# Branch B's values as channel x token for two heads side by side

## The chip, the core and the metric

One program on one core of a Trainium2 chip. The metric is the device time of one execution in microseconds, the median of several runs; smaller is better. Another number, the span, is the time from the first to the last instruction of the one execution that was profiled.

## The reference, cut to what matters

One layer over 256 tokens of 1024 channels, all in float32: a projection, three token mixers (A, B, C), gates, an output projection, and then a mixture of 32 experts. Branch B is chunked attention with 8 heads of 64 channels:

```
def one_chunk(c):
    ...
    s = jnp.einsum('blhd,bkhd->bhlk', qc, kc).astype(jnp.float32) * scale + bias
    s = jnp.where((start + kpos) >= 0, s, NEG)
    p = jax.nn.softmax(s, axis=-1).astype(v.dtype)
    return jnp.einsum('bhlk,bkhd->blhd', p, vc)
...
y = g[..., 0, :] * (ha @ w_br[0]) + g[..., 1, :] * (hb @ w_br[1]) + g[..., 2, :] * (hc @ w_br[2])
```

With 256 tokens, tokens 0 to 127 see only keys 0 to 127, and tokens 128 to 255 see all 256 keys. A head's weights are therefore three blocks of 128x128. The product that follows, `hb @ w_br[1]`, contracts over channels, so it needs branch B's values with channels on partitions.

## The kernel before, in words

The work of TensorE is written out by hand in slots `i` = 0, 1, 2, ... Each slot has up to two parts. The second part is one piece of the input projection (`PIECES`, 33 of them, slots 0 to 32). From slot 21 on the pieces are those of the gates: 16 float32 products of a 128x128 tile with 256 moving columns (line 1501). The first part, `unit_steps`, belongs to the 16 units of attention work (`UNITS`: 4 heads of A, 4 of C, 8 of B). Unit `u` begins in slot 12 + u and is worked on in four slots in a row, so that in one slot four units stand at four steps:

- slot 12 + u: scores (line 1392). For branch B the scores of two heads are computed together in the slot of the even unit, in 64-row tiles side by side. VectorE adds the bias and takes the maximum (line 998), ScalarE takes the exponential with its row sum (line 836), VectorE the reciprocal `rc` of the sums (line 1061) and signals `p_ready`.
- one slot later: TensorE transposes the three blocks of weights into `turn_ps` (line 1409), and ScalarE copies them to `PT[0]` (line 797) when the product of the unit before has read it.
- two slots later: TensorE computes token x channel values in `value_ps` (lines 1421 to 1423), with the turned weights as the 128x128 tile and the values as the moving columns, 64 of them for B. For B, VectorE scales the result by `rc` into `hx` (line 1027) and signals `hx_ready`.
- three slots later: where the unit is in `turned` (every unit of A and C, every second of B) TensorE transposes the two token blocks into `outT_ps` (line 1431) and ScalarE copies them to `branchT` (line 822).

The units of B are 8 to 15, so their scores stand in slots 20 to 27, their transposes in 21 to 28, their products in 22 to 29, and the transposes of the results in slots 24, 26, 28 and 30. An even slot from 22 on holds the product of an even head; the pair is complete in the odd slot. In slot 28 ScalarE also loads a table (line 786) and takes the sigmoid of seven gates (line 790) ahead of its other work.

After the last slot come 12 pieces of the branch products (line 1524), the output projection, routing, and 16 passes over the experts (lines 478, 531 and 549), whose weights SP loads into a ring of buffers as the places come free. Line 478 computes two experts side by side: 64 tokens each, as two tiles of 128 rows x 64 columns that write the two partition halves of one PSUM bank. SP's loads for experts 3 onwards wait in its queue behind the waits on branch-stage pieces (line 632), on `pv_done`, `sc_read` and `hx_ready`.

Of the kernel before, what the change touches and what calls it, by code (L numbers as in the profile page):

```python
# [25 lines left out]
ALU = mybir.AluOpType  # L26
# [5 lines left out]
P = 128  # L32
SEQ, D = 256, 1024
# [112 lines left out]
def build_hybrid_layer(nc, x, norm1_g, w_in, a_conv_w, a_conv_b, a_gate_bias, a_out_norm_g,  # L146
# [4 lines left out]
    with ctx:  # L151
# [57 lines left out]
        yT = mid[:, 6144:8192].rearrange("p (k t) -> p k t", t=SEQ)  # L209
        S1 = [work[:, 2048 + 384 * n:2432 + 384 * n] for n in range(2)]  # L210
        S2 = [work[:, 2816 + 384 * n:3200 + 384 * n] for n in range(2)]
        PT = [work[:, 3584:3968]]
        hx = [work[:, 3968 + 256 * n:4224 + 256 * n].rearrange("p (t c) -> p t c", t=TT) for n in range(2)]
        squares = work[:, 4480:4608]

# [160 lines left out]
        IG = [p[0] for p in PIECES].index("igate")  # L376
        turned = [u for u, (br, h) in enumerate(UNITS) if br != "B" or h % 2]
        normed = [u for u, (br, h) in enumerate(UNITS) if br != "B"]

        def freed(i):  # L380

# [235 lines left out]
        with nc.Block() as block:  # L617
            @block.sync
            def _(sp):
                for t in range(TT):  # L620
                    sp.dma_start(xs[:, t, :], x[0, P * t:P * t + P, :]).then_inc(x_in[t], 16)
                for n, key in enumerate(blocks[:-1]):
                    if n >= 2:
                        sp.wait_ge(piece_done, last_piece[n - 2] + 1)
                    src_ap, k = block_source(key)
                    if n == 0:

                        sp.dma_start(block_sb(n, k)[:, :, 0:SEQ], src_ap[:, :, 0:SEQ]).then_inc(half_in, 16)
                        sp.dma_start(block_sb(n, k)[:, :, SEQ:], src_ap[:, :, SEQ:]).then_inc(block_in[n % 2], 16)
                        load_rest(sp)  # L630
                        continue
                    sp.dma_start(block_sb(n, k), src_ap).then_inc(block_in[n % 2], 16)
                    if n == 1:
                        load_tables(sp)
                    if n == 3:
                        for j in range(3):
                            load_chunk(sp, j)
                    if n == n_in + 2:

                        sp.wait_ge(pv_done, NU)  # L640
                        sp.wait_ge(sc_read, NU)
                        src_ap, k = block_source(blocks[-1])
                        sp.dma_start(block_sb(n_in + 4, k), src_ap).then_inc(last_block_in, 16)
                        sp.wait_ge(hx_ready, NU)
                        for j in range(3, 6):
                            load_chunk(sp, j)

# [87 lines left out]
            def _(act):  # L735
# [33 lines left out]
                for i in range(NP + DRAIN + 1):  # L769
# [23 lines left out]
                    if u is not None:  # L793
                        act.wait_ge(tp_done, u + 1)
                        if u >= 1:
                            act.wait_ge(pv_done, u)
                        act.copy(PT[0], turn_ps[:, 0:384]).then_inc(pt_ready, 1)

                    u = unit_in_slot(i, 2)
                    if u is not None and UNITS[u][0] != "B":  # L800
# [16 lines left out]
                    u = unit_in_slot(i, 3)  # L817
                    if u is not None and u in turned:
                        br, h = UNITS[u]
                        ch = h // 2 if br == "B" else h  # L820
                        act.wait_ge(xt_done, turned.index(u) + 1)
                        act.copy(branchT[:, BR[br], ch, :], outT_ps[:, 0:SEQ]).then_inc(branch_ready, 1)

                    u = unit_in_slot(i, 0)
                    if u is not None:
# [113 lines left out]
            def _(dve):  # L939
# [18 lines left out]
                for i in range(NP + DRAIN + 1):  # L958
# [55 lines left out]
                            dve.tensor_tensor(mm[z], nm[z][:, 0:2], cum[:, h:8:4], ALU.subtract).then_inc(mx_ready, 1)  # L1014

                    u = unit_in_slot(i, 2)
                    if u is not None:
                        br, h = UNITS[u]
                        q, z = u % 2, u % 3
                        dve.wait_ge(pv_done, u + 1)  # L1020
                        nx = turned.index(u) if u in turned else turned.index(u + 1)
                        if nx >= 2:
                            dve.wait_ge(xt_done, nx - 1)
                        H = hx[nx % 2]
                        if br == "B":
                            for t in range(TT):
                                ins = dve.tensor_scalar(H[:, t, 64 * (h % 2):64 * (h % 2) + 64], value_ps[:, 64 * t:64 * t + 64],
                                                        rc[z][:, t:t + 1], None, ALU.mult)
                                if t:
                                    ins.then_inc(hx_ready, 1)  # L1030
                                else:
                                    ins.then_inc(v_step, 1)
                                    steps += 1
                                    dve.wait_ge(v_step, steps)
                        else:
                            dve.wait_ge(hn_ready, normed.index(u) + 1)
                            if br == "A":
                                dve.wait_ge(outgate_ready, 2)
                                dve.tensor_tensor(rr[z], rsu[z], rc[z][:, 0:2], ALU.mult).then_inc(v_step, 1)
                                steps += 1  # L1040
                                dve.wait_ge(v_step, steps)
                            for t in range(TT):
                                sc_ap = (rr if br == "A" else rsu)[z][:, t:t + 1]
                                g_ap = out_gate[:, t, P * h:P * h + P] if br == "A" else gc08
                                ins = dve.scalar_tensor_tensor(out=H[:, t, :], in0=value_ps[:, P * t:P * t + P], scalar=sc_ap, in1=g_ap,
                                                               op0=ALU.mult, op1=ALU.mult)
                                if t:
                                    ins.then_inc(hx_ready, 1)
                                else:
                                    ins.then_inc(v_step, 1)  # L1050
                                    steps += 1
                                    dve.wait_ge(v_step, steps)

                    u = unit_in_slot(i, 0)
                    if u is not None:
# [2 lines left out]
                        dve.wait_ge(ex_done, u + 1)  # L1058
                        if br != "A":
                            if br == "B":  # L1060
                                dve.reciprocal(rc[z][:, 0:2], sm[z][:, 0:2]).then_inc(p_ready, 1)
                            else:
                                dve.reciprocal(rc[z][:, 0:4], sm[z][:, 0:4]).then_inc(v_step, 1)
                                steps += 1
                                dve.wait_ge(v_step, steps)

                                dve.tensor_scalar(nl[z], rc[z][:, 2:4], neg_lam, None, ALU.mult).then_inc(v_step, 1)
                                steps += 1
                                dve.wait_ge(v_step, steps)
                                for t in range(TT):  # L1070
                                    sa = slice(0, 128) if t == 0 else slice(128, 384)
                                    dve.tensor_scalar(S2[q][:, sa], S2[q][:, sa], nl[z][:, t:t + 1], None, ALU.mult).then_inc(v_step, 1)
                                    steps += 1
                                for t in range(TT):
                                    sa = slice(0, 128) if t == 0 else slice(128, 384)
                                    dve.wait_ge(v_step, steps)
                                    dve.scalar_tensor_tensor(out=S2[q][:, sa], in0=S1[q][:, sa], scalar=rc[z][:, t:t + 1],
                                                             in1=S2[q][:, sa], op0=ALU.mult, op1=ALU.add).then_inc(p_ready if t else v_step, 1)
                                    if not t:
                                        steps += 1  # L1080
# [277 lines left out]
            def _(pe):  # L1358
# [11 lines left out]
                def unit_steps(i):  # L1370
# [38 lines left out]
                            ins = pe.transpose(turn_ps[:, P * j:P * j + P], S[:, P * j:P * j + P], ident)  # L1409
                        ins.then_inc(tp_done, 1)  # L1410
                    u = unit_in_slot(i, 2)
                    if u is not None:
                        br, h = UNITS[u]
                        pe.wait_ge(pt_ready, u + 1)
                        if u >= 1:
                            pe.wait_ge(hx_ready, u)
                        name, dv = dict(A=("av", 128), B=("bv", 64), C=("cv", 128))[br]
                        if h == 0:
                            wait_values(pe, name)
                        v = vals[:, VAL[name], :, dv * h:dv * h + dv]  # L1420
                        pe.matmul(value_ps[:, 0:dv], PT[0][:, 0:128], v[:, 0, :], start=True, stop=True)
                        pe.matmul(value_ps[:, dv:2 * dv], PT[0][:, 128:256], v[:, 0, :], start=True, stop=False)  # L1422
                        pe.matmul(value_ps[:, dv:2 * dv], PT[0][:, 256:384], v[:, 1, :], start=False, stop=True).then_inc(pv_done, 1)  # L1423
                    u = unit_in_slot(i, 3)
                    if u is not None and u in turned:
                        nx = turned.index(u)
                        pe.wait_ge(hx_ready, u + 1)
                        if nx >= 1:
                            pe.wait_ge(branch_ready, nx)
                        for t in range(TT):  # L1430
                            ins = pe.transpose(outT_ps[:, P * t:P * t + P], hx[nx % 2][:, t, :], ident)
                        ins.then_inc(xt_done, 1)

                def input_gates(part):
# [230 lines left out]
```

## Time and profile before

| | us |
|---|---|
| median of 3 runs | 587.33 |
| lowest and highest | 587.29, 587.59 |
| the profiled execution's own time | 586.83 |
| its span | 584.9 |

| engine | busy us | share of the span |
|---|---|---|
| TensorE (PE) | 565.7 | 97% |
| TensorE weight loads (PEld), beside PE | 376.4 | 64% |
| VectorE (DVE) | 138.0 | 24% |
| ScalarE (ACT) | 122.0 | 21% |
| GpSimd (POOL) | 38.1 | 7% |

A busy PE is modelled from pipelined instructions, so its share says that it was occupied, not that it ran at its peak. The chain of work that ended last runs backwards from the last instruction, at each step to what released it, or to the instruction before it on its engine; a line of it covers the time from the end of the step before to the end of its own. In the timeline a line covers the instructions from the first start to the last end, so that lines of TensorE overlap.

### The profile page before, as it was taken

The page shows a single profiled execution, that of the slowest core. Times are in us where ns is not written, and L with a number is a line of the kernel's source. Part 1 is how long each engine was busy: PE and PEld are TensorE (multiplying, and loading weights), DVE is VectorE, ACT ScalarE, POOL GpSimd, SP SyncE. Part 2 cuts the span into 40 slices and gives each one's busy share as a digit, 9 for nine tenths or more (in the row PEclk, how much of TensorE's full clock was granted, in tenths as well). Part 3 has the DMA queues.
Part 4 walks back from the last instruction along what each step waited for, and adds up shares of the span by engine and source line. Part 5 has one row for each costly group of instructions (what it writes and reads, how often), then busy time and mean ns, then how long its engine had stood idle before and what let it go on. Part 6 is the DMA issues. An engine that isn't in the chain of part 4 may idle for free.

```text
span 584.9 us, 8308 instructions
## 1 busy us (share of the span) xinstructions
PE 565.7 (97%) x3290; PEld 376.4 (64%) x3290; DVE 138.0 (24%) x515; ACT 122.0 (21%) x311; POOL 38.1 (7%) x39
## 2 busy tenths in 40 slices
PE   4999999999999999999999999899999999999995
PEld 3885488678856888888887457555444455554441
DVE  2441202234431221000111135311222111112222
ACT  4101212335643222501000125011111111111111
POOL 0011700100110000000033000000000000000000
PEclk9999999999999999999999999899999999999999
DMA  9949444441244322344499915699999999999972
GB/s 276 291 141 381 144 143 145 144 145 53 92 145 143 119 78 94 143 143 145 150 394 406 418 75 211 247 420 421 420 420 420 421 419 422 420 421 421 420 321 75
DMA packets 41461, 150.70 MB, mean 258 GB/s; under 512 B 6300, under 2 KB 8780, under 8 KB 29004
## 3 DMA queue, kind: packets, MB, share of 16 engines
q1 hardware_dynamic: 40640, 149.25, 65.5%
q10 hardware_dynamic: 780, 0.89, 0.5%
q8 instruction: 28, 0.46, 0.3%
q14 instruction: 13, 0.11, 0.1%
HBM read 149.07 MB, written 1.05 MB: 257 GB/s over the span
## 4 chain that ended last, share of the span: by engine, by line
PE 96%; DVE 1%; DMA 1%; ACT 0%; issue 0%; DVEq 0%; ACTq 0%
PE piece L1501 29%; PE score L478 10%; PE sum_ps L478 10%; PE piece L1482 9%; PE piece L1524 7%; PE score L531 5%; PE piece L549 5%; PE piece L1559 5%; PE outT_ps L531 5%; PE score L1392 2%; PE sum_ps L1451 1%; PE turn_ps L1409 1%; DMA cst<-constants_dram 1%; PE piece L1578 1%; PE value_ps L1422 1%; PE value_ps L1423 1%
## 5 line engine op out<-in xcount | busy, mean ns | idle before, releaser
L1501 PE MATMUL piece<-mid,stream 128*128 128x256 f32 x768 | 170.5, 380 | 0.3 <-DVE st L973 0.3
L1501 PEld LDWEIGHTS piece<-mid,stream 128*128 128x128 f32 x768 | 144.4, 190 | 22.1 <-issue 3.1
L1482 PE MATMUL piece<-stream,mid 128*128 128x512 f32 x128 | 57.1, 595 | 0.0
L1524 PE MATMUL piece<-mid,stream 128*128 128x256 f32 x192 | 41.6, 379 | 0.0
L1482 PEld LDWEIGHTS piece<-stream,mid 128*128 128x128 f32 x128 | 23.7, 190 | 26.4 <-issue 26.3
L1524 PEld LDWEIGHTS piece<-mid,stream 128*128 128x128 f32 x192 | 36.5, 190 | 5.0
L478 PE MATMUL sum_ps<-early,work 128*64 128x256 f32 x176 | 32.3, 380 | 0.5 <-DVE work L467 0.5
L549 PE MATMUL piece<-work 64*128 64x512 f32 x60 | 29.7, 615 | 0.3 <-ACT work L540 0.3
L478 PE MATMUL score<-early,work 128*64 128x256 f32 x192 | 25.3, 380 | 0.0
L478 PEld LDWEIGHTS sum_ps<-early,work 128*64 128x64 f32 x176 | 19.6, 137 | 7.1 <-issue 0.8
L467 DVE COPY work<-stream 128x256 f32 x64 | 14.4, 289 | 39.6 <-issue 31.4
L540 ACT COPY work<-score 128x512 f32<-128x512 f32 x16 | 9.4, 585 | 61.2 <-PE score L531 61.2
L478 PE MATMUL sum_ps<-mid,work 128*64 128x256 f32 x96 | 21.5, 381 | 0.0
L478 PEld LDWEIGHTS score<-early,work 128*64 128x64 f32 x192 | 15.6, 137 | 9.0 <-issue 2.5
L878 ACT ACTIVATE gates<-piece 128x512 f32<-128x512 f32 x12 | 7.2, 597 | 64.9 <-PE piece L1501 64.9
L729 POOL TENSOR_TENSOR mid<-mid,work 128x512 f32<-128x512 f32 x8 | 10.1, 1268 | 138.9 <-DVE work L1180 138.9
L478 PE MATMUL sum_ps<-stream,work 128*64 128x256 f32 x80 | 18.1, 381 | 0.0
L508 DVE COPY work<-score 128x256 f32<-128x256 f32 x8 | 3.4, 425 | 62.1 <-PE score L501 62.1
L836 ACT ACTIVATE work<-work,st 128x128 f32<-128x128 f32 (+1 forms) x40 | 17.4, 448 | 2.2 <-DVE st L1014 2.2
L508 DVE COPY work<-sum_ps 128x256 f32<-128x256 f32 x8 | 3.4, 424 | 58.0 <-PE sum_ps L501 58.0
L549 PE MATMUL turn_ps<-work 64*128 64x512 f32 x30 | 16.8, 641 | 0.0
L700 POOL TENSOR_TENSOR early<-work,mid 128x512 f32<-128x512 f32 x8 | 10.1, 1266 | 91.7 <-ACT mid L850 91.7
(265 smaller groups left out, 738.1 us busy)
## 6 DMA issues: line engine op xcount, KB each, us to landing
stream<-in_w_in_dram SPq DMA_DIRECT2D x15, 2048.0 KB, 7.8
early<-in_w_e_up_dram SPq DMA_DIRECT2D x13, 1024.0 KB, 21.2
early<-in_w_e_gate_dram SPq DMA_DIRECT2D x10, 1024.0 KB, 13.6
mid<-in_w_e_down_dram SPq DMA_DIRECT2D x8, 1024.0 KB, 24.5
expert<-in_w_e_gate_dram SPq DMA_DIRECT2D x7, 1024.0 KB, 21.0
early<-in_w_e_down_dram SPq DMA_DIRECT2D x7, 1024.0 KB, 24.6
mid<-in_w_e_up_dram SPq DMA_DIRECT2D x7, 1024.0 KB, 20.6
stream<-in_w_branch_dram SPq DMA_DIRECT2D x3, 2048.0 KB, 7.7
```

Of the source, the lines that this page charges most:

```text
L467: dve.tensor_copy(xw[i][:, :, TWIN * t:TWIN * t + TWIN], xg[:, :, bass.ds(offs[i][t], TWIN)]).then_inc(S["xw_ready"], 1)
L478: ins = pe.matmul(up[WIN * i:WIN * i + WIN, D_EXPERT * part:D_EXPERT * (part + 1)], xw[i][:, k, :], turned_in(places_in[i])[:, k, :], star ...
L531: ins = pe.matmul(down_ps[half][out_at:out_at + TWIN, :], hidT[:, in_at:in_at + TWIN], rows_in(down_in[i])[:, f, 512 * half:512 * half + 5 ...
L549: ins = pe.matmul(acc_ps[t][half][:, :], selT[rows, :], ysb[rows, 512 * half:512 * half + 512], start=first(m), stop=False)
L700: pool.tensor_tensor(qk[:, at:at + 2, :].rearrange("p n t -> p (n t)"), ug[n % 2], rs_w[n % 2], ALU.mult).then_inc(qk_ready, 1)
L729: pool.tensor_tensor(o, o, sq[j % 2], ALU.add).then_inc(y_ready, 1)
L836: last = act.activation(ap, ap, ACT.Exp, bias=nm[z][:, col:col + 1], **kw)
L1392: ins = pe.matmul(ps[:, at:at + seen], q[:, tokens:tokens + 128], k[:, 0:seen], start=True, stop=True)
L1482: ins = pe.matmul(ps[:, :], hT[:, k, P * n:P * n + P], w[:, k, :], start=(k == 0), stop=(k == KD - 1))
L1501: ins = pe.matmul(ps[:, SEQ * half:SEQ * half + SEQ], w[:, k, P * ch:P * ch + P], hT[:, k, :], start=(k == 0), stop=(k == KD - 1))
L1524: ins = pe.matmul(piece_ps[i % 2][:, SEQ * half:SEQ * half + SEQ], w[:, k, P * ch:P * ch + P], branchT[:, BRANCH_ORDER[j // 4], k, :], sta ...
L1559: ins = pe.matmul(piece_ps[i % 2][:, :], yT[:, k, P * t:P * t + P], w[:, k, :], start=(k == 0), stop=(k == KD - 1))
```

## The change

For branch B alone, the weights are divided by their row sums before they are transposed: after the reciprocal VectorE scales the two token blocks of `S1`, 128x128 and 128x256, in place. ScalarE copies the turned weights of the even head to a second buffer `PT[1]`, those of the odd head to `PT[0]`. In the odd slot TensorE then computes the values of both heads as channel x token: the head's values (keys x 64 channels) are the tile, the turned weights are the moving columns, and the two heads write partitions 0 to 63 and 64 to 127 of `value_ps`. Keys 0 to 127 take 256 moving columns, keys 128 to 255 take 128. ScalarE copies `value_ps` straight to `branchT` a slot later. The scaling of the values (line 1027), the products of even slots and the transposes into `outT_ps` are gone for B, and `hx_ready` counts 8 units, not 16, which the SP queue and TensorE's first pair wait for.

```diff
--- before.py
+++ after.py
@@ -209,7 +209,7 @@
         yT = mid[:, 6144:8192].rearrange("p (k t) -> p k t", t=SEQ)
         S1 = [work[:, 2048 + 384 * n:2432 + 384 * n] for n in range(2)]
         S2 = [work[:, 2816 + 384 * n:3200 + 384 * n] for n in range(2)]
-        PT = [work[:, 3584:3968]]
+        PT = [work[:, 3584:3968], work[:, 2816:3200]]
         hx = [work[:, 3968 + 256 * n:4224 + 256 * n].rearrange("p (t c) -> p t c", t=TT) for n in range(2)]
         squares = work[:, 4480:4608]
 
@@ -377,6 +377,10 @@
         turned = [u for u, (br, h) in enumerate(UNITS) if br != "B" or h % 2]
         normed = [u for u, (br, h) in enumerate(UNITS) if br != "B"]
 
+        def turned_weights(u):
+
+            return PT[1 if UNITS[u][0] == "B" and u % 2 == 0 else 0]
+
         def freed(i):
 
             return i // 2 + 1
@@ -641,7 +645,7 @@
                         sp.wait_ge(sc_read, NU)
                         src_ap, k = block_source(blocks[-1])
                         sp.dma_start(block_sb(n_in + 4, k), src_ap).then_inc(last_block_in, 16)
-                        sp.wait_ge(hx_ready, NU)
+                        sp.wait_ge(hx_ready, len(normed))
                         for j in range(3, 6):
                             load_chunk(sp, j)
 
@@ -793,8 +797,8 @@
                     if u is not None:
                         act.wait_ge(tp_done, u + 1)
                         if u >= 1:
-                            act.wait_ge(pv_done, u)
-                        act.copy(PT[0], turn_ps[:, 0:384]).then_inc(pt_ready, 1)
+                            act.wait_ge(pv_done, u - u % 2 if UNITS[u][0] == "B" else u)
+                        act.copy(turned_weights(u), turn_ps[:, 0:384]).then_inc(pt_ready, 1)
 
                     u = unit_in_slot(i, 2)
                     if u is not None and UNITS[u][0] != "B":
@@ -817,9 +821,12 @@
                     u = unit_in_slot(i, 3)
                     if u is not None and u in turned:
                         br, h = UNITS[u]
-                        ch = h // 2 if br == "B" else h
-                        act.wait_ge(xt_done, turned.index(u) + 1)
-                        act.copy(branchT[:, BR[br], ch, :], outT_ps[:, 0:SEQ]).then_inc(branch_ready, 1)
+                        if br == "B":
+                            act.wait_ge(pv_done, u + 1)
+                            act.copy(branchT[:, BR[br], h // 2, :], value_ps[:, 0:SEQ]).then_inc(branch_ready, 1)
+                        else:
+                            act.wait_ge(xt_done, turned.index(u) + 1)
+                            act.copy(branchT[:, BR[br], h, :], outT_ps[:, 0:SEQ]).then_inc(branch_ready, 1)
 
                     u = unit_in_slot(i, 0)
                     if u is not None:
@@ -1014,42 +1021,30 @@
                             dve.tensor_tensor(mm[z], nm[z][:, 0:2], cum[:, h:8:4], ALU.subtract).then_inc(mx_ready, 1)
 
                     u = unit_in_slot(i, 2)
-                    if u is not None:
+                    if u is not None and u in normed:
                         br, h = UNITS[u]
                         q, z = u % 2, u % 3
                         dve.wait_ge(pv_done, u + 1)
-                        nx = turned.index(u) if u in turned else turned.index(u + 1)
-                        if nx >= 2:
-                            dve.wait_ge(xt_done, nx - 1)
-                        H = hx[nx % 2]
-                        if br == "B":
-                            for t in range(TT):
-                                ins = dve.tensor_scalar(H[:, t, 64 * (h % 2):64 * (h % 2) + 64], value_ps[:, 64 * t:64 * t + 64],
-                                                        rc[z][:, t:t + 1], None, ALU.mult)
-                                if t:
-                                    ins.then_inc(hx_ready, 1)
-                                else:
-                                    ins.then_inc(v_step, 1)
-                                    steps += 1
-                                    dve.wait_ge(v_step, steps)
-                        else:
...
@@ -1058,7 +1053,13 @@
                         dve.wait_ge(ex_done, u + 1)
                         if br != "A":
                             if br == "B":
-                                dve.reciprocal(rc[z][:, 0:2], sm[z][:, 0:2]).then_inc(p_ready, 1)
+                                dve.reciprocal(rc[z][:, 0:2], sm[z][:, 0:2]).then_inc(v_step, 1)
+                                steps += 1
+                                dve.wait_ge(v_step, steps)
+                                dve.tensor_scalar(S1[q][:, 0:128], S1[q][:, 0:128], rc[z][:, 0:1], None, ALU.mult).then_inc(v_step, 1)
+                                steps += 1
+                                dve.tensor_scalar(S1[q][:, 128:384], S1[q][:, 128:384], rc[z][:, 1:2], None,
+                                                  ALU.mult).then_inc(p_ready, 1)
                             else:
                                 dve.reciprocal(rc[z][:, 0:4], sm[z][:, 0:4]).then_inc(v_step, 1)
                                 steps += 1
@@ -1409,26 +1410,41 @@
                             ins = pe.transpose(turn_ps[:, P * j:P * j + P], S[:, P * j:P * j + P], ident)
                         ins.then_inc(tp_done, 1)
                     u = unit_in_slot(i, 2)
-                    if u is not None:
+                    if u is not None and UNITS[u][0] != "B":
                         br, h = UNITS[u]
                         pe.wait_ge(pt_ready, u + 1)
                         if u >= 1:
                             pe.wait_ge(hx_ready, u)
-                        name, dv = dict(A=("av", 128), B=("bv", 64), C=("cv", 128))[br]
+                        name, dv = dict(A=("av", 128), C=("cv", 128))[br]
                         if h == 0:
                             wait_values(pe, name)
                         v = vals[:, VAL[name], :, dv * h:dv * h + dv]
                         pe.matmul(value_ps[:, 0:dv], PT[0][:, 0:128], v[:, 0, :], start=True, stop=True)
                         pe.matmul(value_ps[:, dv:2 * dv], PT[0][:, 128:256], v[:, 0, :], start=True, stop=False)
                         pe.matmul(value_ps[:, dv:2 * dv], PT[0][:, 256:384], v[:, 1, :], start=False, stop=True).then_inc(pv_done, 1)
+                    elif u is not None and u % 2:
+
+                        h = UNITS[u][1] - 1
+                        pe.wait_ge(pt_ready, u + 1)
+                        if h == 0:
+                            pe.wait_ge(hx_ready, len(normed))
+                            wait_values(pe, "bv")
+                        else:
+                            pe.wait_ge(branch_ready, turned.index(u))
+                        for keys_of, at in ((0, 0), (1, 128)):
+                            for j in range(2):
+                                v = vals[:, VAL["bv"], keys_of, B_DH * (h + j):B_DH * (h + j) + B_DH]
+                                ins = pe.matmul(value_ps[B_DH * j:B_DH * j + B_DH, at:SEQ], v, turned_weights(u - 1 + j)[:, 2 * at:2 * at + SEQ - at],
+                                                start=(keys_of == 0), stop=(keys_of == 1))
+                                if keys_of:
+                                    ins.then_inc(pv_done, 1)
                     u = unit_in_slot(i, 3)
-                    if u is not None and u in turned:
-                        nx = turned.index(u)
+                    if u is not None and u in normed:
                         pe.wait_ge(hx_ready, u + 1)
-                        if nx >= 1:
-                            pe.wait_ge(branch_ready, nx)
+                        if u >= 1:
+                            pe.wait_ge(branch_ready, u)
                         for t in range(TT):
-                            ins = pe.transpose(outT_ps[:, P * t:P * t + P], hx[nx % 2][:, t, :], ident)
+                            ins = pe.transpose(outT_ps[:, P * t:P * t + P], hx[u % 2][:, t, :], ident)
                         ins.then_inc(xt_done, 1)
 
                 def input_gates(part):
```

TensorE, the odd slot 23 and the even slot 24 as far as its piece, before. `score` are the scores, `turn_ps` the transposed weights, `value_ps` the products, `outT_ps` the transposes of the results, `piece` the gate pieces:

```order
L1409 MATMUL turn_ps<-cst,work 128x128 x3
L1421 MATMUL value_ps<-early,work 128x64
L1422 MATMUL value_ps<-early,work 128x64
L1423 MATMUL value_ps<-early,work 128x64
L1501 MATMUL piece<-mid,stream 128x256 x16
L1392 MATMUL score<-early 128x128 x2
L1392 MATMUL score<-early 128x256 x2
L1409 MATMUL turn_ps<-cst,work 128x128 x3
L1421 MATMUL value_ps<-early,work 128x64
L1422 MATMUL value_ps<-early,work 128x64
L1423 MATMUL value_ps<-early,work 128x64
L1431 MATMUL outT_ps<-cst,work 128x128 x2
```

The same slots of the changed kernel:

```order
L1410 MATMUL turn_ps<-cst,work 128x128 x3
L1437 MATMUL value_ps<-work,early 64x256 x2
L1437 MATMUL value_ps<-work,early 64x128 x2
L1517 MATMUL piece<-mid,stream 128x256 x16
L1393 MATMUL score<-early 128x128 x2
L1393 MATMUL score<-early 128x256 x2
L1410 MATMUL turn_ps<-cst,work 128x128 x3
L1517 MATMUL piece<-mid,stream 128x256 x16
```

The even slot has no product and no transposes of results any more, and the odd slot has the products of two heads, between the transposes and the piece.

VectorE in the odd slot 23, before. Line 998 is the bias with the maximum, line 1008 its negation, line 1061 the reciprocal:

```order
L998 ISA work,st<-score,early 128x128
L998 ISA st 128x1
L998 ISA work,st<-score,early 128x256
L998 ISA st 128x1
L1008 TENSOR_SCALAR st<-st 128x2
L1027 TENSOR_SCALAR work<-value_ps,st 128x64 x2
L1061 RECIPROCAL st<-st 128x2
```

The same place of the changed kernel:

```order
L1005 ISA work,st<-score,early 128x128
L1005 ISA st 128x1
L1005 ISA work,st<-score,early 128x256
L1005 ISA st 128x1
L1015 TENSOR_SCALAR st<-st 128x2
L1056 RECIPROCAL st<-st 128x2
L1059 TENSOR_SCALAR work<-work,st 128x128
L1061 TENSOR_SCALAR work<-work,st 128x256
```

The scalings of the values (line 1027) have left, and behind each reciprocal stand two scalings of weights, which the transposes of the next slot wait for.

## Rows read from the trace of the kernel before

**Rows 1.** The page: busy us of an engine, and the chain's shares by engine.

```profile
PE 565.7 (97%) x3290; PEld 376.4 (64%) x3290; DVE 138.0 (24%) x515; ACT 122.0 (21%) x311; POOL 38.1 (7%) x39
PE 96%; DVE 1%; DMA 1%; ACT 0%; issue 0%; DVEq 0%; ACTq 0%
```

**Rows 2.** Busy time by stage; the first line names the columns.

```profile
core 0: us, PE busy (x) PEld busy (x) DVE busy (x) ACT busy (x) POOL busy (x), PEclk, DMA share, GB/s
190.00:262.00 72.00, 72.00 (x384) 62.91 (x381) 10.64 (x53) 19.93 (x53) 0.00 (x0) 1.00 0.33 117
380.00:585.00 205.00, 197.99 (x1608) 96.90 (x1604) 43.21 (x138) 24.48 (x47) 0.00 (x0) 0.99 0.94 388
```

**Rows 3.** The chain, slots 24 and 25: start us, us, engine, line and records.

```profile
206.62 0.86 PE score L1392 x8
207.48 0.48 PE turn_ps L1409 x3
207.96 0.17 PE value_ps L1421 x2
208.13 0.22 PE value_ps L1422 x2
208.35 0.22 PE value_ps L1423 x2
208.57 0.23 PE outT_ps L1431 x2
208.80 6.91 PE piece L1501 x32
215.71 0.33 PE turn_ps L1409 x3
...
216.66 6.96 PE piece L1501 x32
```

**Rows 4.** TensorE's timeline, expert stage, 32-column tiles, then 64: start, us, operation.

```profile
426.93 0.59 PE L531 MATMUL outT_ps<-stream,work 128*32 128x512 f32 x1
...
427.36 0.59 PE L531 MATMUL outT_ps<-stream,work 128*32 128x512 f32 x1
...
427.90 0.43 PE L478 MATMUL sum_ps<-mid,work 128*64 128x256 f32 x1
427.91 0.43 PE L478 MATMUL sum_ps<-gates,work 128*64 128x256 f32 x1
428.17 0.38 PE L478 MATMUL sum_ps<-mid,work 128*64 128x256 f32 x1
...
428.39 0.38 PE L478 MATMUL sum_ps<-mid,work 128*64 128x256 f32 x1
```

**Rows 5.** All records of line 1422: min/median/max ns, first and last start, forms.

```profile
L1422 PEld LDWEIGHTS value_ps<-early,work x32: 192/192/192, 115.7 to 248.7; 128*128 128x128 f32 x32
L1422 PE MATMUL value_ps<-early,work x32: 275/275/275, 115.8 to 248.8; 128*128 128x128 f32 x16, 128*128 128x64 f32 x16
```

**Rows 6.** VectorE: groups 130 to 180 us (busy us, mean ns), then timeline.

```profile
L1072 DVE TENSOR_SCALAR work<-work,st 128x256 f32<-128x256 f32 x4 | 1.4, 347 | 0.0
L1072 DVE TENSOR_SCALAR work<-work,st 128x128 f32<-128x128 f32 x4 | 1.1, 286 | 0.1
...
201.15 0.17 DVE L1061 RECIPROCAL st<-st 128x2 f32<-128x2 f32 x1 [0.84 <-ACT work L836]
```

**Rows 7.** Timeline of slots 28 and 29, ScalarE, then TensorE.

```profile
241.26 1.28 ACT L786 ACT_TABLE_LOAD   x1
...
246.21 0.46 ACT L797 COPY work<-turn_ps 128x384 f32<-128x384 f32 x1
...
241.62 7.07 PE L1501 MATMUL piece<-mid,stream 128*128 128x256 f32 x32
248.53 0.33 PE L1421 MATMUL value_ps<-early,work 128*128 128x64 f32 x2
```

**Rows 8.** SP's waits: for whom, us in total, times, longest us.

```profile
SPq L632 <- PE piece L1501: 178.8, 12, 19.6
```

More of the change, by code:

```diff
@@ L1020, in _ @@
                         dve.wait_ge(pv_done, u + 1)
-                        nx = turned.index(u) if u in turned else turned.index(u + 1)
-                        if nx >= 2:
-                            dve.wait_ge(xt_done, nx - 1)
-                        H = hx[nx % 2]
-                        if br == "B":
-                            for t in range(TT):
-                                ins = dve.tensor_scalar(H[:, t, 64 * (h % 2):64 * (h % 2) + 64], value_ps[:, 64 * t:64 * t + 64],
-                                                        rc[z][:, t:t + 1], None, ALU.mult)
-                                if t:
-                                    ins.then_inc(hx_ready, 1)
-                                else:
-                                    ins.then_inc(v_step, 1)
-                                    steps += 1
-                                    dve.wait_ge(v_step, steps)
-                        else:
[L1036 to L1039, printed above, removed]
@@ new lines, in _ @@
+                        if u >= 2:
+                            dve.wait_ge(xt_done, u - 1)
+                        H = hx[u % 2]
+                        dve.wait_ge(hn_ready, normed.index(u) + 1)
+                        if br == "A":
+                            dve.wait_ge(outgate_ready, 2)
+                            dve.tensor_tensor(rr[z], rsu[z], rc[z][:, 0:2], ALU.mult).then_inc(v_step, 1)
+                            steps += 1
+                            dve.wait_ge(v_step, steps)
@@ new lines, in _ @@
+                        for t in range(TT):
+                            sc_ap = (rr if br == "A" else rsu)[z][:, t:t + 1]
+                            g_ap = out_gate[:, t, P * h:P * h + P] if br == "A" else gc08
+                            ins = dve.scalar_tensor_tensor(out=H[:, t, :], in0=value_ps[:, P * t:P * t + P], scalar=sc_ap, in1=g_ap,
+                                                           op0=ALU.mult, op1=ALU.mult)
+                            if t:
+                                ins.then_inc(hx_ready, 1)
+                            else:
+                                ins.then_inc(v_step, 1)
@@ L1040, in _ @@
                                 steps += 1
                                 dve.wait_ge(v_step, steps)
[L1042 to L1052, printed above, removed]
@@ L1060, in _ @@
                             if br == "B":
-                                dve.reciprocal(rc[z][:, 0:2], sm[z][:, 0:2]).then_inc(p_ready, 1)
+                                dve.reciprocal(rc[z][:, 0:2], sm[z][:, 0:2]).then_inc(v_step, 1)
+                                steps += 1
+                                dve.wait_ge(v_step, steps)
+                                dve.tensor_scalar(S1[q][:, 0:128], S1[q][:, 0:128], rc[z][:, 0:1], None, ALU.mult).then_inc(v_step, 1)
+                                steps += 1
+                                dve.tensor_scalar(S1[q][:, 128:384], S1[q][:, 128:384], rc[z][:, 1:2], None,
+                                                  ALU.mult).then_inc(p_ready, 1)
                             else:
@@ L1423, in unit_steps @@
                         pe.matmul(value_ps[:, dv:2 * dv], PT[0][:, 256:384], v[:, 1, :], start=False, stop=True).then_inc(pv_done, 1)
+                    elif u is not None and u % 2:
[4 more added lines that the diff above has]
+                            wait_values(pe, "bv")
+                        else:
+                            pe.wait_ge(branch_ready, turned.index(u))
[6 more added lines that the diff above has]
+                                    ins.then_inc(pv_done, 1)
                     u = unit_in_slot(i, 3)
-                    if u is not None and u in turned:
-                        nx = turned.index(u)
+                    if u is not None and u in normed:
                         pe.wait_ge(hx_ready, u + 1)
-                        if nx >= 1:
-                            pe.wait_ge(branch_ready, nx)
+                        if u >= 1:
+                            pe.wait_ge(branch_ready, u)
                         for t in range(TT):
-                            ins = pe.transpose(outT_ps[:, P * t:P * t + P], hx[nx % 2][:, t, :], ident)
+                            ins = pe.transpose(outT_ps[:, P * t:P * t + P], hx[u % 2][:, t, :], ident)
                         ins.then_inc(xt_done, 1)
```

## The prediction

> **What bounds the kernel now.** I read the page first: busy shares, then the chain that ended last. TensorE is busy for 97% of the span and the chain is 96% PE [rows 1]; the reader should see that only TensorE time, or a wait that TensorE did not have before, can move the end. Then the busy table by stage: between 190 and 262 us, the stretch in which branch B's values are computed, TensorE has no idle time at all, the granted clock is 1.00 of full speed, VectorE works 10.6 us of 72 and ScalarE 19.9 [rows 2]. So what TensorE no longer does here is gained, and what VectorE or ScalarE do more is free as long as it is in time. The chain in order of time gives each slot's steps start to end [rows 3], the timeline of the expert stage shows two 64-column tiles running side by side [rows 4], and the rows of one product say what a product of branch B costs [rows 5].
>
> In the rows a float32 product stands as two matmul records, a transpose as one. A 128x256 record takes 6.91/32 = 0.216 us of TensorE (the 32 records of a gate piece, [rows 3]); its printed duration of 380 ns overlaps the next one. I cost everything by the chain's steps, not by durations.
>
> **What the change removes from TensorE.** Per pair of heads two slots are touched. Before, each head has three products with 64 columns moving: in the even slot from 207.96 to 208.57, 0.61 us, in the odd slot from the end of the transposes at 216.04 to 216.66, 0.62 us [rows 3]. With 64 moving columns a record still takes about 0.11 us, the same as for branches A and C with 128 columns, and the weight load beside it is that of a 128x128 tile [rows 5]: the products are paced by their weights, not by what they stream. The two transposes of the finished pair (outT_ps) take 0.23 us more [rows 3]. Together 1.46 us for a pair, 4 pairs: **5.84 us removed**. The first slot's transposes for branch C stay.
>
> **What it adds to TensorE.** Per pair two products of 256 columns and two of 128, each on a tile of 128x64, two tiles beside each other. Row for row this form stands in the expert stage: two records on the two halves of one PSUM bank start 10 ns apart (427.90 and 427.91), and the next step comes 0.22 us after the one before (428.17, 428.39) [rows 4]. So a step of two 256-column records costs 0.216 us and not twice that. The pair needs two steps of 256 columns and two of 128: 2 x 0.216 + 2 x 0.11 = 0.65 us.
>
> Then the change of tile shape, which the removed products did not have. Into 128x64 tiles: from the last step of the shape before (427.36) to the first (427.90) there are 0.54 us, where the step is 0.43 (426.93 to 427.36), so 0.11; and the first step lasts 0.27 (427.90 to 428.17) in place of 0.22, so 0.05: 0.16 us [rows 4]. Back to the full array: the nearest rows are the transposes, which take 0.48 us behind the scores (64-row tiles) and 0.33 us where no other shape came before: 0.15 us [rows 3]. Entry and exit together 0.31 us. The scores bear out the size: eight records with 0.65 us of stream take 0.86 + 0.15 [rows 3], 0.36 more, with weights twice as wide. Sum per pair 0.65 + 0.31 = 0.96 us, **3.84 us added**. Bounds: 0.65 a pair if the drains vanish in what is queued, 1.01 at the scores' price, and 2 x 0.65 + 0.31 = 1.61 if the tiles do not overlap. I take 0.96, since the two entries that I use are rows with the same tile.
>
> Weighed against the Trainium skill, "TensorEngine Tiling (Array Packing)", Tiling Modes, Key Properties: it says that changing the tiling mode drains the TensorE, while tiles of one mode run independently. The rule speaks against this change, which puts a switch in and out into four slots; by the second half of the rule alone the gain would be 3.2 us, by both with the drains that the rows show 2.0 us. The trace agrees with both halves in this kernel.
>
> **What moves on VectorE.** The sixteen scalings of 128x64 values leave (two for each head) and for each head two scalings of weights come, 128x128 and 128x256: 0.29 + 0.35 us by branch C's rows of the same operation and shape [rows 6]. They stand between the reciprocal and the signal for the transposes. In the odd slot the reciprocal ends at 201.15 + 0.17 = 201.32, so the weights would be ready near 201.95; TensorE starts its next transposes at 207.5 [rows 3, 6]. Cover 5.5 us for 0.63; the work that hides it is the gate piece of 6.9 us. In the other slots it is over 4 us. Queued behind on VectorE are only the next head's bias and maximum, whose exponential on ScalarE belongs to a slot that has not begun. If the cover were gone it would cost 8 x 0.63 = 5 us.
>
> **What moves on ScalarE.** The copy of the turned weights waits for a product pair instead of every product; for the first head of a pair it comes some 0.3 us later in its slot, for the second earlier. Behind it stand the copy to branchT, now from value_ps and a slot's length after the product, and the exponentials, all covered by the same piece. The tightest place is slot 28: a table load at 241.26 and seven sigmoids stand ahead of the last copy of turned weights, which starts at 246.21 and takes 0.46: 246.67 [rows 7]. Slot 28 loses its products and transposes, so TensorE would want these weights at 241.62 - 0.84 + 6.91 = 247.7 instead of 248.53 [rows 3, 7]. Cover 1.0 us, against 1.9 before; nothing to pay.
>
> **What moves on the DMA queue.** SP waits for 8 finished normalised units instead of 16, behind two waits of which one is for the last product, and all of it behind a wait for a piece of the branch stage, where this line waits longest [rows 8]. No load starts earlier than its TensorE event allows. All loads of the expert stage hang on events later than slot 30, so that stage, in which the DMA share is 0.94 [rows 2], moves forward as a whole: TensorE and its loads shift by the same amount and the gain isn't given back there.
>
> **Sum.** 3.84 - 5.84 = **-2.0 us**. The profiled execution took 586.83 us (span 584.9 us); it would become 584.8. The median of the three runs is 587.33, 0.5 us above it, so the forecast is 587.33 - 2.0 = 585.3 us. Its own bounds: 1.01 a pair gives 585.5, 0.81 (half of the switches hidden) gives 584.7.
>
> **Rivals.**
> 1. *The switches are hidden.* 0.65 a pair, -0.81 x 4 = -3.2 us: 584.1. Against it: both rows of a switch show it in steady work with all weights in place. Chance 7%.
> 2. *The two tiles run one after the other.* Unlike in the expert stage, each tile has only two products here, and their moving data are two different buffers that ScalarE wrote. 1.61 a pair, +0.15 x 4 = +0.6 us: 587.9, no difference. Against it: the expert stage's tiles also stream two different buffers, and overlap from their first record on [rows 4]. Chance 7%.
> 3. *Every handover between the two tiles drains as a switch does.* Place: the three handovers inside each group of four products. 1.30 + 0.31 + 3 x 0.16 = 2.09 a pair, +0.63 x 4 = +2.5 us: 589.8, slower. It decides from 1.46 + 1.17/4 = 1.75 us a pair on. Against it: handovers 10 ns apart in the expert stage. Chance 3%.
> 4. *A dependency takes the gain*, most likely the sigmoids of slot 28 if they end over 1.0 us later, or the added scalings; the time would lie between 586 and 588. Against it: the covers above. Chance 4%.
> 5. *The expert stage does not move with the rest*, because its DMA share is near full and the order of loads and reads meets differently. Then up to all of the gain is lost: 586.3 to 587.3. Against it: its loads are freed by TensorE's own events. Chance 4%.
>
> **How the numbers follow.** The forecast, 584.6 to 585.7, has 75%. The range takes in rival 1 and the near end of rivals 4 and 5: 584.0 to 586.4. A measurement of this kernel can tell about 0.2%, 1.17 us, from no change: the bounds are 586.16 and 588.50. Faster: forecast, rival 1 and a part of 4 and 5, 0.85; same: rival 2 and most of 4 and 5, 0.11; slower: rival 3 and a rest, 0.04.
>
> **What would show it.** In the profile of the changed kernel: records of value_ps as 128x64 tiles in twos some 10 ns apart; a pair's step in the chain near 0.8 us with about 0.15 us on the step behind it (the sum 0.96); even slots without scores 0.8 us shorter and odd slots 0.35 us longer; no wait of TensorE between 170 and 262 us; the branch-stage pieces starting 2.0 us earlier and the end as well. Records of value_ps one after the other 0.2 us apart would show rival 2 or 3; a wait of TensorE for ScalarE near 247 us rival 4; a branch stage 2 us earlier with an end that is not, rival 5.

## The result, and the profile after

| | kernel before | changed kernel |
|---|---|---|
| median us (11 runs each) | 587.21 | 583.59 |
| lowest and highest | 586.62, 587.62 | 582.74, 585.80 |
| profiled execution, span | 586.83, 584.9 | 583.70, 581.8 |

The ratio is 0.9943, 95% interval 0.9933 to 0.9954: faster by 3.6 us, where 2.0 us were forecast. 583.59 lies below the range of 584.0 to 586.4.

The page of the changed kernel, beside [rows 1], shows nothing of where it came from: TensorE is busy for 97% and carries 96% of the chain, as before.

```profile
PE 562.7 (97%) x3266; PEld 372.6 (64%) x3266; DVE 137.7 (24%) x515; ACT 122.1 (21%) x311; POOL 38.2 (7%) x39
```

The chain of the changed kernel in order of time (start us, us, engine, line, records), which answers to [rows 3]; line 1393 are the scores, 1410 the transposes, 1437 the new products, 1517 the gate pieces, 1540 the branch products, 482 the first product of an expert pass:

```profile
190.16 0.86 PE score L1393 x8
191.01 0.48 PE turn_ps L1410 x3
191.49 0.22 PE outT_ps L1447 x2
191.71 6.91 PE piece L1517 x32
198.62 0.33 PE turn_ps L1410 x3
198.94 0.80 PE value_ps L1437 x8
199.75 7.10 PE piece L1517 x32
206.85 0.86 PE score L1393 x8
207.71 0.48 PE turn_ps L1410 x3
208.18 6.91 PE piece L1517 x32
...
275.66 41.44 PE piece L1540 x192
...
365.72 7.14 PE score L482 x64
```

The same three places of the kernel before:

```profile
189.63 0.86 PE score L1392 x8
...
277.20 41.44 PE piece L1524 x192
...
367.29 8.78 PE score L478 x64
```

Five differences add up to the span's:

| stretch | before | after | difference |
|---|---|---|---|
| start to the scores of slot 22 | 189.63 | 190.16 | +0.53 |
| these scores to the branch products | 87.57 | 85.50 | -2.07 |
| branch products to the first expert pass | 90.09 | 90.06 | -0.03 |
| first expert pass, line 478 (482) | 8.78 | 7.14 | -1.64 |
| its end to the end of the span | 208.83 | 208.94 | +0.11 |

The first is chance: it arises in the first 16 records of a gate piece, which neither kernel changes and which took 3.65 us before and 4.21 us after; over all profiled executions of this case the scores of slot 22 begin up to 1.3 us apart. Without it the profiled pair would differ by 3.63 us, as the medians do (3.62).

```profile
12.48 3.65 PE piece L1501 x16
...
12.45 4.21 PE piece L1517 x16
```

The second is the change, and it is the forecast's 2.0. The fourth is a stage 90 us further on, where no line was touched. Why the same 64 records took 1.64 us less there is told by the busy time by stage (columns as in [rows 2], PEclk is the granted clock). Before:

```profile
364.00:366.00 2.00, 0.99 (x5) 0.69 (x3) 0.87 (x2) 1.68 (x4) 0.00 (x0) 1.00 0.10 12
366.00:368.00 2.00, 0.71 (x4) 0.58 (x6) 1.87 (x15) 0.00 (x0) 0.00 (x0) 0.81 0.89 274
368.00:370.00 2.00, 2.00 (x12) 1.19 (x11) 0.63 (x4) 0.00 (x0) 0.00 (x0) 0.50 0.57 242
370.00:372.00 2.00, 2.00 (x19) 1.34 (x17) 0.00 (x0) 0.00 (x0) 0.00 (x0) 0.84 0.00 0
```

And after:

```profile
364.00:366.00 2.00, 0.28 (x4) 0.27 (x6) 1.50 (x12) 0.31 (x1) 0.00 (x0) 1.00 0.64 201
366.00:368.00 2.00, 2.00 (x22) 1.61 (x20) 1.00 (x9) 0.00 (x0) 0.00 (x0) 1.00 0.81 336
368.00:370.00 2.00, 2.00 (x22) 1.61 (x20) 0.00 (x0) 0.00 (x0) 0.00 (x0) 1.00 0.00 0
```

In both, TensorE waits 2.3 us for VectorE's copies of the tokens (engine waiting, whom for, us in total, times, longest us; before, then after). Before, the granted clock falls to half behind that wait (from 2.4 to 1.2 GHz), and the first 3 us of the pass run at 12 records in 2 us in place of 22. In the changed kernel the same wait of the same length leaves the clock at 1.00.

```profile
PE score L478 <- DVE work L467: 2.3, 1, 2.3
PE score L482 <- DVE work L471: 2.3, 1, 2.3
```

### The profile page after: what moved, and what is told of

It is laid out like the page before. It is cut to its first block, busy times and chain, and to the rows that moved or that the text cites. A ratio compares the mean times of both kernels' runs of the same rounds, so it can differ in the third digit from the quotient of the medians.

```text
span 581.8 us, 8244 instructions
## 1 busy us (share of the span) xinstructions
PE 562.7 (97%) x3266; PEld 372.6 (64%) x3266; DVE 137.7 (24%) x515; ACT 122.1 (21%) x311; POOL 38.2 (7%) x39
## 4 chain that ended last, share of the span: by engine, by line
PE 96%; DVE 1%; DMA 1%; ACT 0%; issue 0%; DVEq 0%; ACTq 0%
PE piece L1517 29%; PE score L482 10%; PE sum_ps L482 10%; PE piece L1498 10%; PE piece L1540 7%; PE score L535 5%; PE piece L553 5%; PE piece L1575 5%; PE outT_ps L535 5%; PE score L1393 2%; PE sum_ps L1467 1%; PE turn_ps L1410 1%; DMA cst<-constants_dram 1%; PE piece L1594 1%; PE score L505 1%; PE value_ps L1437 1%
```

## The experiments

Theory A: 2.0 us of the gain are TensorE work saved in branch B's slots; 1.6 us are the missing drop of the clock, which depends on where the wait falls. Theory B: the second part comes from weight loads that meet TensorE otherwise, and the clock only goes along. In e1, e2 and e5 to e8 one more line `keep_clock(2)` stands in the wait, so that the drop can't disturb the comparison of the rest; both kernels already have such lines ahead of it. `keep_clock(n)` issues n products of 128x512 whose result nobody reads ("filler").

**e1 and e2, filler in the wait.** The same line in both kernels:

```diff
                 gather(1)
+                keep_clock(2)
                 pe.wait_ge(xg_ready_a, KD + 6)
```

The kernel before with it:

> The kernel before with two 128x512 products of filler work (0.86 us each, their result unused) behind the last gather, in the 2.3 us in which TensorE waits for the first expert pass. Theory A (2.0 us of the gain are TensorE work in slots 22 to 30, the other 1.6 us are a drop of the granted clock to half speed behind that wait, which the changed kernel mostly doesn't have): the drop goes here too, the first expert pass takes 7.1 us and not 8.8, the time is about 585.6 us, 1.6 less than before. Theory B (the 1.6 us come from weight loads that meet TensorE earlier, the clock is a companion only): 587.2, no change.

The changed kernel with it:

> The changed kernel with the same two filler products in the same place. Theory A: the median stays within 0.3 us of the changed kernel's 583.6, and the runs near 585.5 (clock 0.995) are gone, since no execution can have the drop. Theory B: 583.6 with the same two kinds of runs. Difference to the kernel before with filler: 2.0 us by A, 3.6 by B.

Measured: 585.26 us (ratio to the kernel before 0.9971, 0.9960 to 0.9982) and 582.83 us (0.9927, 0.9914 to 0.9940). The chain of e1 has the pass at the same place as before, at full speed:

```profile
367.26 7.14 PE score L478 x64
```

The wait left is 0.6 us. So the drop cost the kernel before 1.9 us by the medians (1.64 us in the pass of the profiled pair), and it goes without any other change; Theory B falls. The two filled kernels differ by 2.4 us, with runs that spread over 1.6 and 1.9 us; their chains give the stage itself as 87.58 and 85.51 us, 2.07 apart. e2 lies 0.8 us below the 583.6 of the changed kernel, where at most 0.3 was expected; whether it beats it stays open, as the intervals of the ratios overlap.

**e3, e4, e9, e10, the wait moved.** The changed kernel with no filler in the wait, but 128x256 products ahead of the branch products, 5, 2, 10 and 16 of them, which shift all that follows:

```diff
+                pe.wait_ge(rs_ready, len(norm_pieces))
+                for _ in range(5):
+                    pe.matmul(sum_ps[:, 0:SEQ], ident, c("iota")[:, 0:SEQ], start=True, stop=True)
                 for j in range(12):
                     i, b = NP + j, n_in + j // 4
```

> The changed kernel with five 128x256 products of filler (0.43 us each, 2.16 us) between slot 33 and the branch products, so that all that follows stands where it stood in the kernel before. Theory A, where the drop depends on when the wait comes: the drop is back in most executions, 587.3 us or a little more, the first expert pass 8.8 us. Theory A', where the drop depends on something else that the change took away: no drop, 585.8 us. Theory B: 587.3 too, but with a first pass that is no longer at half clock.

> As the run before with two products of filler, 0.86 us. Theory A: between the two, 584.5 us without the drop and 586.1 with it, a mixture of both likely. Theory A': 584.5 in nearly all. Theory B: a steady 584.8 to 585.2 without half clock.

> The changed kernel with ten filler products (4.3 us) ahead of the branch products: the first expert pass begins near 370.1 us. If the drop comes wherever TensorE's 2.3 us wait comes late enough (as the earlier padded runs have it: none with a pass beginning at 366.6, a drop at 368.6): drop, 583.6 + 4.3 + 1.6 = 589.5. If it depends on where the wait lies in some recurring pattern: no drop is possible, 587.9.

> The same with sixteen filler products (6.9 us): pass from about 372.8 us. Late enough means drop: 583.6 + 6.9 + 1.6 = 592.1. Without a drop 590.5, which would say that the place matters and not lateness.

Only the profiled execution of a kernel shows where its clock fell; the others have a mean granted clock alone, and 0.995 or 0.996 is taken for a drop. It fits: of the 13 profiled executions of this case the two with such a mean have the half clock in the first pass, and the other eleven, at 0.997 or more, do not.

| kernel | first pass from, profiled execution | its length | median us | executions at 0.995 or 0.996 |
|---|---|---|---|---|
| changed | 365.72 | 7.14 | 583.59 | 2 of 11 |
| e4, +0.86 | 366.64 | 7.14 | 584.51 | 0 of 5 |
| before | 367.29 | 8.78 | 587.17 | 35 of 42 |
| e3, +2.16 | 368.60 | 8.83 | 586.83 | 9 of 11 |
| e9, +4.3 | 370.39 | 7.14 | 588.62 | 3 of 10 |
| e10, +6.9 | 372.14 | 7.14 | 591.68 | 2 of 4 |

(The row of before takes the runs made beside e1 to e4, 16 of 18, and beside e5 to e8, 19 of 24, each with a median of 587.17. e9, e10 and e11 ran on another chip, where it had 587.09 and 11 of 14.) With the changed code and the old place, e3, the drop is back, with its records at half pace. Counted from the scores of slot 22 the pass begins 177.75 us later in e3 and 177.66 in the kernel before; the other 1.2 us between 368.60 and 367.29 are chance ahead of these scores.

```profile
368.60 8.83 PE score L482 x64
```
```profile
368.00:370.00 2.00, 1.40 (x14) 1.17 (x16) 1.83 (x16) 0.00 (x0) 0.00 (x0) 0.98 0.94 389
370.00:372.00 2.00, 2.00 (x12) 1.39 (x10) 0.00 (x0) 0.00 (x0) 0.00 (x0) 0.50 0.27 107
```

(Here the clock falls only just before 370 us, over 1 us after the wait has ended and the pass has begun; before, it falls about when the wait ends.)

With 2 us more, e9, it is away again in the profiled execution:

```profile
370.39 7.14 PE score L482 x64
```

So the place sets how often the drop comes, and not what the change took away; nor is it the filler ahead of the branch products, which e4 and e9 have too. With 4 to 11 executions in each row of changed code, the shares are rough. That it would come wherever the wait is late enough, as I had written for e9 and e10, was wrong: at +4.3 us most executions are without it again, and at +6.9 us two of four. What the place is measured against stays open.

**e11, one filler product in the kernel before.**

> The kernel before with one filler product behind the last gather: the wait shrinks from 2.3 to about 1.4 us and begins 0.86 later. If what TensorE has missed by then decides, the drop goes and the time is 585.3 to 585.6; if a wait of 1.4 us at this place is still enough, it stays 587.2.

The line is `keep_clock(1)` in the same place. Measured 585.71 us (0.9971, 0.9953 to 0.9988), no execution of five at 0.995 or 0.996, pass at 368.44 of 7.14 us; the trace has the wait at 1.4 us. Shortened so far, it did not cost the clock in these five, where the kernel before lost it in 11 of 14 on the same chip. Over all kernels with filler in the wait, none of 50 executions shows the lower mean clock.

**e5, the VectorE half alone**, on the kernel before with filler: the two scalings of weights as in the change, the values multiplied by 1.0.

```diff
-                                        rc[z][:, t:t + 1], None, ALU.mult)
+                                        1.0, None, ALU.mult)
```

> The kernel before with filler, plus only the VectorE half of the change: weights scaled ahead of their transposes, values then multiplied by 1.0 into the same buffer. If the scalings are hidden behind the gate pieces as the prediction said: the slots of branch B are as long as before to 0.05 us each, the time is that of the kernel before with filler, about 585.3. If the 0.63 us of scalings are on the path: 8 x 0.63 = 5 us more, 590.

Measured 585.60 us (0.9976, 0.9964 to 0.9987). From the scores of slot 22 to the branch products 87.58 us (189.54 to 277.12), as in e1 (189.60 to 277.18). The scalings are hidden.

**e6, e7, e8, the form of the product**, on the changed kernel with filler. In e6 the tile is 128 channels wide and each head has its own columns of the bank; e7 is the same with the 64-channel tile on partitions 0 to 63; e8 keeps the change's tiles and turns the loops:

```diff
-                        for keys_of, at in ((0, 0), (1, 128)):
-                            for j in range(2):
+                        for j in range(2):
+                            for keys_of, at in ((0, 0), (1, 128)):
```

> The changed kernel with filler, but with both heads' 128 channels as one full 128x128 tile, once for each head's weights; the needed half of each result is copied. The stream is 2 x (0.43 + 0.22) = 1.30 us a pair, with no change of tile shape. If a change in and out costs 0.30 us as I have it: 1.30 against 0.95, +0.35 a pair, +1.4 us, 584.3. If the changes of shape cost nothing and the pair costs 0.65: the difference would be 2.6 us, 585.4.

> The changed kernel with filler, both heads on the same 64 columns of the array (partitions 0 to 63, beside each other in the bank), head after head, so nothing can overlap. Expected 1.30 + 0.30 = 1.6 us a pair, +0.65, +2.6 us, 585.4. It prices the overlap; were the two tiles of the change not overlapping, this would cost nothing against it.

> The changed kernel with filler and the two tiles, but written head after head (256 and 128 columns of one head, then of the other) instead of alternating. If matmuls start in program order, the second head can only begin when the last product of the first has begun: about 1.1 to 1.2 us of stream a pair in place of 0.65, +2 us, 584.8. If each tile takes its own products independently of the order in the program: no change, 582.8.

| | stage, us | product step | gate piece behind it | median us |
|---|---|---|---|---|
| e2 (the change) | 85.51 | 0.80 | 7.10 | 582.83 |
| e8, head after head | 85.53 | 0.81 | 7.10 | 583.70 |
| e6, full tile | 86.76 | 1.31 | 6.91 | 584.91 |
| e7, no overlap | 88.07 | 1.45 | 7.10 | 586.26 |

(Stage: chain, from the scores of slot 22 to the branch products.) The full tile's product step and piece:

```profile
198.42 1.31 PE value_ps L1438 x8
199.73 6.91 PE piece L1518 x32
```

and without overlap:

```profile
198.44 1.45 PE value_ps L1438 x8
199.89 7.10 PE piece L1518 x32
```

e7 minus e2 is 2.56 us, 0.64 a pair: that is the overlap, all of it. e6 has no change of tile shape and pays 1.31 + 6.91 = 8.22 for what the change does in 0.80 + 7.10 = 7.90: 0.32 a pair, where I expected 0.35. So the switches cost what the prediction took for them: e7 minus e6 is 1.45 - 1.31 = 0.14 going in and 7.10 - 6.91 = 0.19 coming out, together 0.33 with the same stream. The medians of e6 and e7 lie 1.21 and 2.56 us above that of e8, which ran beside them, as the stages do (1.23 and 2.54). e2's median comes from five earlier runs and lies 0.87 us below e8's, though their stages are alike to 0.02 us. Of the two times expected for e8, 584.8 and 582.8, the stage bears out the second; the median of its four runs lies between them.

## Why the prediction was wrong, point by point

- **What is removed, 5.84 us.** Right: the even slots lost their products and transposes, and the pieces behind them are unchanged at 6.91.
- **What is added, 0.96 a pair.** Right: 0.80 in the product step and 0.19 on the piece behind it is 0.99. The piece behind a narrow product had 6.96 before, [rows 3], so 0.05 of it was there already, a saving that the forecast left out: 1.46 + 0.05 - 0.99 = 0.52 a pair, 2.08 for four. The net, forecast -2.0, measured -2.07 between the same two places of the chains. The upper bound was 1.61 a pair, and e7, which is that case, has 1.45 + 0.19 = 1.64.
- **Switches, 0.31 a pair.** Right, by e6 and e7: 0.33. Rival 1 (hidden switches, 584.1 us) lies nearest to the measured time, but not for its reason: the chains exclude it.
- **VectorE.** Right. In the changed kernel the second scaling of slot 23 ends at 202.02, against transposes at 207.71:

```profile
201.67 0.35 DVE L1061 TENSOR_SCALAR work<-work,st 128x256 f32<-128x256 f32 x1
```

- **ScalarE in slot 28.** Right: the last copy of turned weights ends at 245.86, TensorE's step with that product begins at 247.04, a cover of 1.2 us where 1.0 was forecast.

```profile
245.40 0.46 ACT L801 COPY work<-turn_ps 128x384 f32<-128x384 f32 x1
...
247.04 0.80 PE value_ps L1437 x8
```

- **"That stage ... moves forward as a whole."** This is the step that failed, and with it the sum. The work and the loads did move as a whole: 90.06 us against 90.09 to the first pass, and 208.94 against 208.83 behind it. The granted clock did not. I had used it only for branch B's slots, and [rows 2] leaves out 262 to 380 us; the row of 368 to 370 us, with a clock of 0.50 behind a wait of 2.3 us, was in the same trace, and a shift of 2 us moved that wait to a place where it mostly costs nothing (2 of 11 executions in place of 35 of 42). The term was sized zero and measured -1.64 us in the profiled pair; e1 shows -1.9 for it with only the filler added, e3 gives it back in 9 of 11. Worked out afterwards with it, the sum is 587.2 - 2.07 - 1.64 = 583.5, for the 583.59 that were measured. The two executions of the changed kernel with a mean clock of 0.995 took 585.38 and 585.80 us: near the 585.3 of the forecast.
- **The chances.** No rival had the clock in it. Rival 5 doubted the same sentence, but expected a loss, and from the loads.

## What to carry to other kernels

Before adding up a gain that shifts everything behind it, read the granted clock of each short stretch to the end of the kernel, and look for a wait of TensorE with half clock behind it: in this kernel such a place turned on or off with a shift of about two microseconds, and it is a term of its own with a price in rows. A filler product in the wait took the drop out of all 50 executions that had one, and made small comparisons cleaner. By the price measured here, putting two products that fill half of the array's columns each side by side pays when the stream they save is more than 0.33 us for each group.

## What the runs showed of the hardware that was not expected

By the mean clocks, a wait of 2.3 us of TensorE cost the half clock in 35 of 42 executions at one place of the program, in 2 of 11 some 2 us earlier, in 9 of 11 back at the old place, and in 3 of 10 another 2 us later. So the same code with the same wait falls into one of two groups of times, whose medians are 1.3 to 2.1 us apart, and the place in the program sets how often each comes.

The two tiles overlapped as well when the program had all products of one head ahead of the other's (e8): the first records of both tiles start within 0.02 us, and the step lasts 0.81 us where products begun in program order would have taken 1.1 or more (an estimate from the steps of e7). The first two records of the group (start, us, operation):

```profile
198.88 0.44 PE L1437 MATMUL value_ps<-work,early 128*64 128x256 f32 x2
```

"TensorE: Matmul & The Clock Gate" of the Trainium skill, The mechanism, says that matmuls start and end strictly in program order and that only weight loads are drawn ahead. The records of e8 do not agree with that across two column tiles; the measurement decides for this kernel, with one limit: the trace doesn't say which place in the program a record has, so that an order changed while the program was built is not excluded. The rule in "TensorEngine Tiling (Array Packing)", Tiling Modes, that a change of mode drains the array, is borne out with a size: 0.33 us for one change in and one out.
